# A hybrid decoder layer: first gate projected during the scan, late modulation summed on VectorE, tokens modulated out of PSUM

**Profiler page.** One profiled execution on the slowest core, in us unless ns is written; L12 is line 12 of the kernel. 1 busy time (PEld: TensorE's weight loads), 2 busy tenths in 40 slices (PEclk: granted clock), 3 DMA queues, 4 the chain that ended last, 5 costly groups with the idle time before them and its releaser, 6 DMA issues.

```text
span 1969.7 us, 24899 instructions; the slowest of 8 cores (1935.4 to 1969.7 us)
## 1 busy us (share of the span) xinstructions
PE 1769.5 (90%) x9716; PEld 838.6 (43%) x9716; DVE 750.7 (38%) x1219; ACT 483.3 (25%) x671; POOL 61.4 (3%) x87
## 2 busy tenths in 40 slices
PE   0337769789999999999999999999999999999997
PEld 0333434344444444444444444444444444444443
DVE  7583775756422222222684013400242004400286
ACT  2353352323211111110355320033101320033120
POOL 0000000000000000000000000000000000000000
PEclk9958768678999999999999999999999999999987
DMA  9996102446468887896517777444344433444622
GB/s 194 206 165 152 67 20 44 74 66 108 84 108 136 136 133 126 131 164 147 162 17 134 129 128 129 86 86 78 62 74 86 86 68 63 85 86 84 126 90 86
DMA packets 47953, 207.15 MB, mean 105 GB/s; under 512 B 2144, under 2 KB 2400, under 8 KB 42976
## 3 DMA queue, kind: packets, MB, share of 16 engines
q0 software_dynamic: 41648, 164.21, 50.0%
q1 hardware_dynamic: 6192, 41.36, 6.0%
HBM read 361.37 MB, written 8.39 MB: 188 GB/s over the span
## 4 chain that ended last, share of the span: by engine, by line
PE 81%; DMA 9%; DVE 6%; ACT 2%; issue 2%; DVEq 0%; ACTq 0%; POOL 0%; POOLq 0%; SPq 0%
PE bank L491 50%; PE bank L797 23%; DMA s_arena<-w_ada 4%; PE bank L572 3%; DMA s_arena<-w_out 2%; PE bank L774 2%; DMA s_arena<-w_in 1%; DMA s_arena<-w_ff 1%; PE bank L498 1%; PE bank L520 1%; DVE s_stat L1208 1%; ACT s_cdb L1056 1%; DMA s_arena<-x_prev 1%; DVE s_arena L1283 1%; DVE s_arena L1414 1%
## 5 line engine op out<-in xcount | busy, mean ns | idle before, releaser
L491 PE MATMUL bank<-s_arena 128*128 128x512 bf16 x4384 | 977.0, 386 | 7.0 <-DMA s_arena<-w_ff 3.7
L491 PEld LDWEIGHTS bank<-s_arena 128*128 128x128 bf16 x4384 | 433.1, 99 | 537.5 <-issue 59.8
L797 PE MATMUL bank<-s_arena 128*128 128x512 bf16 x2048 | 454.3, 386 | 0.0
L797 PEld LDWEIGHTS bank<-s_arena 128*128 128x128 bf16 x2048 | 203.1, 99 | 250.3 <-issue 37.2
L1106 ACT ACTIVATE s_cdb<-bank 128x512 f32<-128x512 f32 x128 | 76.3, 596 | 608.0 <-PE bank L491 608.0
L1543 DVE TENSOR_TENSOR s_arena<-bank,s_arena 128x512 f32<-128x512 f32 x96 | 66.4, 691 | 410.9 <-PE bank L797 410.9
L1026 ACT ACTIVATE s_arena<-bank 128x512 f32<-128x512 f32 x96 | 57.3, 597 | 346.5 <-PE bank L491 346.5
L774 PE MATMUL bank<-s_arena 128*128 128x512 bf16 x512 | 114.6, 385 | 3.6 <-DMA s_arena<-w_out 2.7
L498 PE MATMUL bank<-s_crep,s_arena 128*128 128x1 bf16 x1024 | 28.9, 164 | 80.5 <-DMA s_arena<-w_ada 80.5
L1108 ACT ACTIVATE s_arena<-s_cdb 128x512 bf16<-128x512 f32 x128 | 80.5, 629 | 12.1 <-ACT s_cdb L1106 0.4
L774 PEld LDWEIGHTS bank<-s_arena 128*128 128x128 bf16 x512 | 50.4, 99 | 65.0 <-issue 7.9
(11 more groups left out here) (201 smaller groups left out, 1107.1 us busy)
## 6 DMA issues: line engine op xcount, KB each, us to landing
s_arena<-w_ff POOLq DMA_DIRECT2D x32, 2048.0 KB, 15.3
s_arena<-w_ada POOLq DMA_DIRECT2D x24, 2048.0 KB, 21.5
s_arena<-w_in POOLq DMA_DIRECT2D x12, 2048.0 KB, 23.1
s_arena<-x_own SPq DMA_DIRECT2D x16, 1024.0 KB, 8.4
s_arena<-x_prev SPq DMA_DIRECT2D x8, 1024.0 KB, 11.7
s_arena<-w_glu POOLq DMA_DIRECT2D x4, 2048.0 KB, 17.7
s_arena<-w_out POOLq DMA_DIRECT2D x4, 2048.0 KB, 30.6
out<-s_arena SPq DMA_DIRECT2D x7, 1024.0 KB, 3.9
```

The lines of the kernel that those rows point to most:

```text
L491: i = t.matmul(fb(b)[:, 0:cols], lhsT=lhs(kc), rhs=rhs(kc), start=(kc == 0), stop=(kc == n - 1))
L797: i = t.matmul(fb(b), lhsT=aT(f)[:, j * 128:(j + 1) * 128], rhs=w[:, f, :], start=(f == 0), stop=(f == 15))
```

**Old kernel.**

- Time, median of 3 runs: 1946.8 us (1945.03 to 1947.99)
- Span of the profiled execution, slowest core: 1969.7 us
- Spans of all cores: 1935.4 to 1969.7 us
- PE busy: 1769.5 us (90%)
- DVE busy: 750.7 us (38%)
- ACT busy: 483.3 us (25%)
- Weight queue (GpSimd's, casts): 164.21 MB, 50.0% of the span's DMA time
- SyncE's queue (no cast): 41.36 MB, 6.0% of the span's DMA time
- HBM read over the span: 361.37 MB

**Reference program.**

```python
mod = silu(c) @ w_ada + b_ada                      # per sequence: sh1, sc1, g1, sh2, sc2, g2
h = layernorm(x) * (1 + sc1) + sh1
proj = h @ w_in                                    # u_ssm 1024, u_pool 1024, g_a 2048, g_b 2048
z = gelu(s5_scan(u_ssm))                           # complex diagonal state, 64 groups of 16
y_a = (z @ w_glu_val) * sigmoid(z @ w_glu_gate)
y_b = (window_means(u_pool) @ w_pool * pool_scale) @ w_pool_out
y = (sigmoid(g_a) * y_a + sigmoid(g_b) * y_b) @ w_out
x = layernorm(ALPHA * x + g1 * y, ln1_g, ln1_b)
h = layernorm(x) * (1 + sc2) + sh2
y = square(relu(h @ w_ff1)) @ w_ff2                # 2048 -> 8192 -> 2048
out = layernorm(ALPHA * x + g2 * y, ln2_g, ln2_b)
```

**Modification.**

- Front: x tiles come through four buffers; they are transposed in pairs, and the shift and scale are applied by ScalarE and VectorE as they leave PSUM, into a two-pair buffer for the tokens ahead. The first `wu` block is loaded after the fourth `ada` block, and parts of its first two products stand between the `ada` products.
- Scan: steps go ahead, own, ahead, own in fours. The 32 groups of `ga` stand three to a step from step 5 on; each result is copied to SBUF and stored in DRAM. All eight pooling projections stand after the scan.
- Merge: the `ga` tile is read back from DRAM, and its sigmoid is taken beside the value and gate groups. The late 16 blocks of `w_ada` come in float32 on SyncE's queue, 128 pieces of 1024 columns through three slots; VectorE multiplies by the conditioning column and sums over them, and TensorE only sums over the 128 partitions.

```diff
 def pe_program(t):
+    def up_part(j, q):
+        w = loaded(t, "wu", 0)
+        evicted(t, ("tr", 0, q))
+        ...
-    def adac(k):
-        w = loaded(t, "adac", k)
-        columns(b, 0, w).then_inc(bank_full[b], 1)
-    def ada_row(*name):
-        w = loaded(t, *name)
-        group(name, 16, lambda kc: crep[:, kc, :], lambda kc: w[:, kc, :])
+    def modulation_row(B):
+        t.wait_ge(mod_rdy, B + 1)
+        b = claim("mod", B)
+        if B < 8:
+            for m in range(4):
+                t.matmul(fb(b)[:, m:m + 1], lhsT=mhi[:, m * 128:(m + 1) * 128], rhs=ones[:, 0:1], start=True, stop=False)
+                i = t.matmul(fb(b)[:, m:m + 1], lhsT=mlo[:, m * 128:(m + 1) * 128], rhs=ones[:, 0:1], start=False, stop=True)
+        else:
+            t.matmul(fb(b), lhsT=ones[:], rhs=mhi, start=True, stop=False)
+            i = t.matmul(fb(b), lhsT=ones[:], rhs=mlo, start=False, stop=True)
+        i.then_inc(bank_full[b], 1)
...
+    for s in range(12, 16):
+        gate_a(3 * s - 16)
+        if s < 15:
+            scan_in(s + 1)
+        if s > 12:
+            z_turned(s - 9)
+        gate_a(3 * s - 15)
+        if s < 14:
+            u_turned(s + 2)
+        gate_a(3 * s - 14)
+        own_y(s)
...
-            for k8 in range(3, 8):
+            for k8 in range(8):
                 pool_in(k8)
...
             for mb in range(4):
...
-                if mb:
-                    adac(2 * mb + 1)
-                w = loaded(t, "ga", mb)
-                for i in range(8):
-                    group(("ga", mb, i), 16, ...)
-                ada_row("g1", mb)
+                    if mb and i == 1:
+                        modulation_row(3 * mb - 1)
...
+                    if i in (2, 6):
+                        modulation_row(3 * mb + i // 4)

 def act_program(s):
+            def modulated(P, q):
+                b = full(s, "tr", P, q)
+                evicted(s, ("adaq", q))
+                if P in (2, 3):
+                    full(s, "up", 1, 2 * P - 3)
+                    s.wait_ge(tail_rdy, P - 1)
+                for kk in range(4):
+                    ...
+                    i = s.activation(out=dst, in_=src, func=AF.Identity, scale=mod1[:, 0, kc:kc + 1], bias=mod1[:, 1, kc:kc + 1])
+                i.then_inc(bank_free[b], 1)
+            def gate_a(*gs):
+                for g in gs:
+                    b = full(s, "ga", g // 8, g % 8)
+                    if g >= 2:
+                        s.wait_ge(ga_st[g % 2], 16 * (g // 2))
+                    s.activation(out=gast[g % 2], in_=fb(b), func=AF.Copy).then_inc(bank_free[b], 1)

 def dve_program(v):
+            def weigh(st):
+                B, pc = st // 8, st % 8
+                v.wait_ge(ms_ld[st % 3], 16 * (st // 3 + 1))
+                w = mslot(st)
+                if pc == 0:
+                    if B:
+                        v.wait_ge(mod_rdy, B)
+                    dv(v.tensor_scalar(out=macc, in0=w[:, 0:512], scalar1=cact[:, 0:1], scalar2=None, op0=ALU.mult))
+                else:
+                    dv(v.scalar_tensor_tensor(out=macc, in0=w[:, 0:512], scalar=cact[:, 2 * pc:2 * pc + 1], in1=macc, op0=ALU.mult, op1=ALU.add))
+                v.scalar_tensor_tensor(out=macc, in0=w[:, 512:1024], scalar=cact[:, 2 * pc + 1:2 * pc + 2], in1=macc, op0=ALU.mult, op1=ALU.add).then_inc(ms_used, 1)
+                v.wait_ge(ms_used, st + 1)
+                if pc == 7:
+                    if B:
+                        full(v, "mod", B - 1)
+                    dv(v.tensor_copy(out=mhi, in_=macc))
+                    v.tensor_tensor(out=mlo, in0=macc, in1=mhi, op=ALU.subtract).then_inc(mod_rdy, 1)
...
             for mb in range(4):
                 for i in range(8):
                     b = full(v, "val", mb, i)
                     evicted(v, ("gate", mb, i))
-                    v.tensor_tensor(out=tmpA[:, i, :], in0=fb(b), in1=gate[i % 2], op=ALU.mult).then_inc(bank_free[b], 1)
+                    v.tensor_tensor(out=gate[i % 2], in0=fb(b), in1=gate[i % 2], op=ALU.mult).then_inc(bank_free[b], 1)
+                    evicted(v, ("val", mb, i))
+                    v.wait_ge(ga_sig, 8 * mb + i + 1)
                     v.tensor_tensor(out=tmpA[:, i, :], in0=tmpA[:, i, :], in1=gate[i % 2], op=ALU.mult).then_inc(ga_used, 1)
+                    for _ in range((1 if mb else 2 * (i >= 4))):
+                        weigh(streamed)
+                        streamed += 1
...
+                    for _ in range((2 if mb < 3 else (3, 3, 3, 3, 3, 1, 0, 0)[i])):
+                        weigh(streamed)
+                        streamed += 1

 def sp_program(y):
+            def gate_back(mb, i):
+                n = 8 * mb + i
+                y.wait_ge(ga_st[n % 2], 16 * (n // 2 + 1))
+                if mb:
+                    y.wait_ge(merged_rdy, n - 7)
+                y.dma_start(out=tmpA[:, i, :], in_=ga_d[n]).then_inc(ga_ld[i], 16)
+            def stream(st):
+                if st >= 3:
+                    y.wait_ge(ms_used, st - 2)
+                y.dma_start(out=mslot(st), in_=w_ada[MOD_BLOCKS[st // 8]][:, 1024 * (st % 8):1024 * (st % 8) + 1024]).then_inc(ms_ld[st % 3], 16)
```

More of the change, by code:

```diff
@@ L440, in build, with mslot @@
         mg = kb(144, 8, F32).rearrange("p (nb n) -> p nb n", nb=4)
+        cdf = cdb[:].rearrange("p a g h -> p (a g h)").bitcast(F32)
+        macc = side[:, 0:512]
+        mhi, mlo = [side[:, 512 + 256 * i:768 + 256 * i].bitcast(BF16) for i in range(2)]
+        ones = ezb
+        def mslot(st):
+            if st % 3 < 2:
+                return kb(152 + 4 * (st % 3), 4, F32)
+            return cdf if st < 96 else kb(192, 4, F32)
         xres = kb(48, 64, F32).rearrange("p (j d) -> p j d", j=8)
@@ L477, in pe_program, with ring_of, claim, group @@
         def pe_program(t):
-            claimed = [0] * 8
-            def claim(*key):
-                b, n = at[key]
-                assert n == claimed[b], key
-                claimed[b] += 1
+            uses = [0] * 8
+            ring, turn = [0, 1, 2, 3, 4, 5, 6, 7], [0]
+            def ring_of(*banks):
+                ring[:] = banks
+                turn[0] = 0
+            def claim(*key, bank=None):
+                if bank is None:
+                    bank = ring[turn[0]]
+                    turn[0] = (turn[0] + 1) % len(ring)
+                assert key not in at, key
+                n = uses[bank]
+                at[key] = (bank, n)
+                uses[bank] += 1
                 if n:
-                    t.wait_ge(bank_free[b], n)
-                return b
-            def group(key, n, lhs, rhs, cols=512):
-                b = claim(*key)
+                    t.wait_ge(bank_free[bank], n)
+                return bank
+            def group(key, n, lhs, rhs, cols=512, bank=None):
+                b = claim(*key, bank=bank)
                 for kc in range(n):
@@ L556, in pe_program @@
             ada(4)
-            trp(4)
-            trp(5)
+            tr(1, 0, 0)
+            for j in range(2):
+                up_part(j, 0)
+            for j in range(2):
+                up_part(j, 1)
+            tr(1, 1, 1)
             ada(5)
-            trp(6)
-            trp(7)
             ada(6)
+            for j in range(2):
+                up_part(j, 2)
+            tr(1, 2, 2)
             ada(7)
-            def u_prev(n2, j):
-                w = loaded(t, "wu", n2)
-                b = claim("up", n2, j)
-                for kc in range(16):
-                    if (n2, j) == (0, 0) and kc % 4 == 0:
-                        t.wait_ge(hp_rdy, kc // 4 + 1)
-                    i = t.matmul(fb(b), lhsT=NP[:, j, kc, :], rhs=w[:, kc, :], start=(kc == 0), stop=(kc == 15))
+            tr(1, 3, 0)
@@ new lines, in pe_program @@
+            for j in range(2):
+                up_part(j, 3)
+            ring_of(6, 7, 4, 5)
+            u_prev(0, 2)
+            u_prev(0, 3)
+            u_prev(1, 0)
+            u_prev(1, 1)
+            u_prev(1, 2)
+            for q in range(4):
+                tr(2, q, q)
+            u_prev(1, 3)
+            u_prev(0, 4)
+            u_prev(0, 5)
+            for q in range(4):
+                tr(3, q, q)
+            u_prev(1, 4)
+            u_prev(1, 5)
+            for q in range(4):
+                tr(4, q, q)
@@ new lines, in pe_program, with scan_in @@
+            u_prev(0, 6)
+            u_prev(0, 7)
+            for q in range(4):
+                tr(5, q, q)
+            u_prev(1, 6)
+            def scan_in(s):
+                evicted(t, ("ug", s))
+                b4 = 4 * STEPS[s][1]
+                for ri in range(2):
+                    b = claim("s", s, ri, bank=ri)
+                    for gi in range(4):
+                        for g2 in range(2):
+                            rows = slice(64 * g2, 64 * g2 + 64)
```

(335 more changed lines are left out.)

808 lines of the change are left out of this document (280 added, 528 removed).

**Estimate beforehand.** Load waits bound the kernel to 156 us, the scan to 457 us, TensorE from 510 to 930 us. Savings of 75 + 12 + 10 + 37 less 15 for stalls, about 120 us, gave 1827 us, range 1780 to 1875.

**After the run.** The edit cost 0.55% of the run time.

The changed kernel took 1955.9 us (median of 5 runs, 1953.86 to 1961.76) beside 1948.0 us for the kernel before on the same chip. The ratio is 1.0055, with a 95% interval of 1.0037 to 1.0073: slower by about 8 us, where about 120 us less had been forecast.

A forecast was written before the change was run, and what follows sets the result against it.

The forecast's parts named there:

- The supply of the stream: Merge: 24 MB of DRAM reads per 69 us block is 348 GB/s, full queues moved about 345; 15 us charged for stalls.
- Front, scan and pooling: Before the merge: 75 us back from scan idle time and clock, 12 from early products and denser front, 10 from pooling.
- The 10 us for spreading the pooling projections: After the scan: spreading eight pooling projections against VectorE's window sums was to save about 10 us.
- The 29.5 us: Scan stretch: taken as TensorE idle time for one w_ada block, within about 58 + 60 us of idle time and lost clock.
- The 58 us of idle time: Scan stretch: TensorE idle time, beside about 60 us of lost clock; 75 us of both together was expected back.
- Modulation off TensorE: Late modulation: TensorE drops products of 28 and 15 us, pays about 6 us for partition sums; 37 us saved.
- VectorE's own work: Merge: two 0.69 us operations per piece, about 4.4 us in a 5.2 us pair of gb and po, 6 in the last block.
- The way to slower: Stream and weight loads starve each other, VectorE holds PSUM banks, scan does not absorb gate groups: 1960 us; slower 0.04.

**Why the prediction was wrong.**

**The main cause: the float32 pieces of the late modulation came too late for VectorE, and TensorE waited in order behind VectorE's rows.** With all but six of the 128 pieces left out, and all of VectorE's work kept, the kernel took 1844.7 us instead of 1955.9: their arrival costs 111 us. The forecast had charged 15 us for it.

The measured times make a ladder. The front and the projected gate alone, with the late modulation multiplied on TensorE again, bring the time from 1947.5 to 1893.5 us (-54). The late modulation on VectorE, with no wait for pieces (all but six are not loaded), makes it 1844.7 us (-49). The real arrival of the pieces makes it 1955.9 us (+111). The sum is +8.

- **The supply of the stream (15 us forecast, 111 measured): the step that failed.** The prediction worked out that the merge needs 348 GB/s of DRAM reads, about as much as full queues had moved, and turned that into a small charge. An average rate was the wrong quantity. With the same DRAM bytes as 2 MB blocks on the weight queue, the merge took 309 us with the DMA share at 0.99. As pieces of 512 KB in three slots it took 375 us with the share at 0.83. A slot is asked for again only when VectorE has used it, so at most three pieces are ahead. With no weight load under way a piece landed in 4.9 us at the median; beside one it took 10.2 us, and the slowest 24.4 us, where VectorE needs two pieces per 5.2 us. Three pieces can't cover such a gap. The size of the piece is not what makes these landings long: with only half the columns of each piece loaded, they still took 10.2 us beside weight loads (2.8 us alone), and the time was 1917.5 us. The other loads do it: with nine weight blocks of the merge cut to their first 512 columns, the time was 1910.2 us, and VectorE's waits for pieces in the second and third merge block were 4.1 and 7.5 us; in the change they were 29.6 and 23.1 us. The Trainium skill, page "DMA: Bandwidth & Descriptors", section "Issuing engines are not separate DMA queues", says that transfers begun by different engines run on the same 16 DMA engines and interleave. By that rule a second queue brings no path of its own, and the trace agrees: 4.9 us alone against 10.2 us beside a weight load.
- **The low clock is a second price of the waits.** In the merge the granted clock was 0.90 (its levels are 1.2 and 2.4 GHz, 0.5 and 1.0), after idle stretches such as the 19.4 us one; without the pieces it was 0.99. Of the 87 us between the two merge windows (374 and 287), 77 us are idle time of TensorE and about 10 us busy time at the lower clock. The forecast had no term for this.
- **Front, scan and pooling (75 + 12 + 10 = 97 us forecast, about 86 measured).** On core 3 the merge began 24 us later (515.5 us, 491.4 before) with the gate's 110 us of matmuls done. The mechanism held: in the scan stretch TensorE is full at a clock of 0.99. The 10 us for spreading the pooling projections could not come: at that place TensorE waited 1.2 us for VectorE's window sums before (core 1) and 1.4 us after. In the first stretch TensorE waits for `w_ada` blocks for 93.7 us (65.5 before, core 3).
- **Why front and gate alone gave 54 us and not 86.** In the kernel with the late modulation on TensorE the merge began at 518 us, which is 83 us gained, but from there on it saved only 81 of the gate's 110 us: its merge took 309 us, and `w_out` and the MLP 1064 us where the kernel before took 1047. About 17 of the missing 29 us are more idle time of TensorE (its wait for `w_out` alone was 9.7 us against 2.3); the rest wasn't separated. The forecast had nothing for it.
- **A row misread.** The 29.5 us that the prediction took for idle time in the scan is the time of one `w_ada` load from issue to landing. TensorE waited 14.6 us for that block on the same core, and 10.9 to 14.6 us on all eight. The 58 us of idle time in its sum came from the window and not from this row, so the sum stands without it. The rows were of the slowest core of the profile, whose merge began at 505.9 us, 14.5 us later than on core 3.
- **Modulation off TensorE (37 us forecast, 49 measured).** Right in kind, and larger. The 49 us lie between the kernel with these products on TensorE and the one without the pieces, so they also hold what less DMA traffic gave, such as the 9.7 us wait for `w_out`.
- **VectorE's own work** was rightly judged to be no limit: 234 us busy in the merge as in the run without pieces (236 us).
- **The way to slower** that was named (the stream and the weight loads starve each other, 1960 us, chance 0.04) is half of what happened. But the scan did absorb the gate groups, and TensorE stopped at the modulation rows, not at held PSUM banks; that its time lies so near the measured one is luck. Its chance was far too small for a sum that already stood at the rate of full queues.

What stays open: how the 111 us divide among the bytes, the fixed cost of a piece and the three slots. Half pieces gave back 38 us and small weight loads 46 us; more slots weren't tried. The order in SyncE's queue, tried by issuing the gate read-backs two iterations later, is worth about 4 us (1952.2 us).

**What to carry to other kernels.**

A stream into a few small slots has to be judged by its longest landing beside the other loads against what the slots hold, not by its mean rate; 2 MB blocks on one queue filled the DMA engines where three slots of 512 KB left them at 0.83. Work taken off TensorE gains nothing if TensorE then waits, in order, for a row that depends on such a stream. Split landing times by what else is under way: the median over all pieces, 5.3 us, showed nothing of the 10 us and more beside weight loads. A DMA row in the chain gives the time from issue to landing, not how long an engine stood idle. Price stages on a core near the median, not only on the slowest one that the page shows.

**What the runs showed of the hardware.**

A 512 KB float32 piece landed in 4.9 us at the median with no casting load under way, and beside one in 10.2 us, at most 24.4 us; a 256 KB one in 2.8 and 10.2 us. VectorE's multiply-and-add of 128x512 float32 took 0.75 us, where its product with a PSUM operand took 0.69. TensorE's wait for one `w_ada` block in the scan was 10.9 to 14.6 us on the eight cores of one profiled execution, though that load took 29.5 us from issue to landing on one of them.
